# Hybrid mixer and mixture of experts: first expert's loads re-placed among the branch weights, last expert's sum moved out of its products

## The chip, the cores and the metric

One core of a Trainium2 chip runs the whole kernel. The metric is the device time in microseconds (us). TensorE (PE) multiplies matrices, VectorE (DVE) and ScalarE (ACT) work element by element, GpSimd (POOL) does a few side jobs, and SyncE (SP) issues nearly all loads, in its program order, to the core's 16 DMA engines.

## What is computed

256 tokens of width 1024 pass one decoder block: two token mixers (GLA and RWKV-7) run side by side, their outputs are projected, gated, added and projected once more, and a mixture of experts follows (32 experts, 4 for each token). A root-mean-square norm closes the block.

```python
h = rms_norm(x, norm_mix_g)
x = x + (g_a * (y_a @ w_branch_a) + g_b * (y_b @ w_branch_b)) @ w_out      # y_a: GLA, y_b: RWKV-7
t = rms_norm(x, norm_ffn_g)
logits = t @ router_w + router_b                 # top 4 of 32, softmax over the four
for e in experts:                                # on the tokens that chose e
    out = clamped_swiglu(t @ w1[e] + b1[e]) @ w2[e] + b2[e]
    y += gate * out
return rms_norm(x + y, norm_final_g)
```

All of it is float32. Each expert has 8 MB of first weights (`w1`) and 4 MB of second weights (`w2`), so all experts together are some 400 MB that have to come from memory.

## The kernel before

**Branch stage.** The weights after the mixers come as blocks of 1 MB, each 1024 rows by 256 columns: `wa` 0 to 3 (branch A) and `wb` 0 to 3 (branch B), alternating, and then `wo` 0 to 3 (output projection). They go through a ring `wring` of three slots, so SP issues a block's load once TensorE has finished the block three places earlier (`await_filled`). ACT makes the high part of a landed block (`branch_split`), DVE makes the rest (`split_branch`), and TensorE multiplies: 48 products for each pair of output tiles. After each `wo` block, DVE adds the two output tiles into the residual `xs` (L1525), and ACT takes their squares (L1047) for the norm that follows.

**Prefetch in the branch stage.** Between the block loads SP issues the loads of expert 0: four slabs of `w1` (0 to 3, 2 MB each) and four of `w2` (4 to 7, 1 MB each). The table `slabs_after` says after which block which slab is issued. Blocks `wb 1`, `wa 2`, `wb 2`, `wa 3`, `wb 3`, `wo 0` to `wo 3` have the slabs: none, 0, none, 1, none, 2, 3, (4, 5), (6, 7). After `wb 1` SP waits for both mixers' results and issues the router weights, the router bias and the norm gain. After `wo 2` it also issues eight small loads with the experts' biases `b1` and `b2` (L591, L592). They land in `b_raw`, which the trace calls `work`.

**Biases.** On ACT, after the squares of `wo 2`'s two tiles, `split_biases` waits for all eight bias loads and makes `b1f` and `b2f` (L1039, L1040). On DVE, after the additions of `wo 2`, `join_biases` waits for these and finishes them (L1516). Both stand in program order ahead of the additions and the squares of `wo 3`. After the last squares SP issues 4 MB more, the second weights of expert 1 (L600, tile `w2s_1`). From there the router's logits, the choice of four, the token gather (L2236) and the experts follow.

**Experts.** In the loop, TensorE works through one expert after another; a slab's buffer comes free when its products are done, and only then does SP issue that slab of the next expert. Products with `w1` are L2273, with `w2` L2318. The result is scaled and split on ACT (`eo_hi`, L1082) and DVE (`eo_lo`, L1626), scattered back to the token rows by four products for each half of the tokens (`spread`, L2357 and L2360), and DVE adds it to the sum `acc`, which is the same memory as `xs`.

**End.** For the last expert no DVE addition follows. Instead, half-way through its `w2` products, TensorE copies the sum into four banks of its accumulator by products with the identity (`keep_sum`, L2344), and the last scatter (`finish`) adds onto them. Two pairs of banks take part, `LAST_BANKS = (6, 1)`: banks 6 and 7 for token half 0, banks 1 and 2 for token half 1. ACT squares each half as soon as its scatter is done (L1102), takes the root (L1105), DVE inverts it (L1693) and writes the scaled result (L1694), and SP stores it.

Of the kernel before, what the change touches and what calls it, by code (L numbers as in the profile page):

```python
# [16 lines left out]
P = 128  # L17
T = 256
NT = T // P
# [194 lines left out]
def bass_hybrid_gla_rwkv7_moe_block(  # L214
# [8 lines left out]
    with ExitStack() as ctx:  # L223
        def sem(name):
            return ctx.enter_context(nc.semaphore(name))
# [296 lines left out]
            "wo": w_out[0].rearrange("(k p) n -> p k n", p=P),  # L522
        }

        ehot_ready, last_scattered = sem("ehot_ready"), sem("last_scattered")
        glu_half, lin_ready, gated_ready = sem("glu_half"), sem("lin_ready"), sem("gated_ready")

        FIRST_BANKS = (0, 3, bank_of[("log", 0)], bank_of[("log", 1)])
# [5 lines left out]
        def _(sp):  # L534
# [7 lines left out]
            def load_slab(i, n):  # L542

                e = i % E
                if n < W1_SLABS:
                    if not (isinstance(i, int) and i == 0):
                        sp.wait_ge(w1_used, (i - 1) * W1_SLABS + (n + 1))
                    sp.dma_start(w1d[:, n, :], w1v[bass.ds(e, 1), :, n, :].rearrange("a p c -> (a p) c")).then_inc(w1_in[n], 16)
                else:
                    k = n - W1_SLABS  # L550
                    if not (isinstance(i, int) and i == 0):
                        sp.wait_ge(w2_used, (i - 2) * 4 + (k + 1))
                    sp.dma_start(w2d[:, k, :], w2v[bass.ds(e, 1), :, k, :].rearrange("a p c -> (a p) c")).then_inc(w2_in[k], 16)

            first_spread = block_index[("wb", 1)]
            slabs_after = dict(zip(range(first_spread, len(blocks)), ((), (0,), (), (1,), (), (2,), (3,), (4, 5), (6, 7))))

            for n, (kind, it) in enumerate(blocks):
                if n >= WRING:

                    await_filled(sp, last_tile(*blocks[n - WRING]))
                if (kind, it) == ("wa", 0):
                    sp.wait_ge(whole, 2)
                    sp.dma_start(xs[:, :, :], x[0].rearrange("(a p) d -> p a d", p=P)).then_inc(x_in, 16)
                dst = wring[:, n % WRING]
                ready = w_in_ready[n % WRING]
                if kind in branch:
                    sp.dma_start(dst, branch[kind][:, :, 256 * it:256 * it + 256]).then_inc(ready, 16)
                elif kind == "qk":
                    sp.dma_start(dst[:, :, 0:P], win[:, :, C_Q + P * it:C_Q + P * it + P]).then_inc(ready, 16)  # L570
                    sp.dma_start(dst[:, :, P:2 * P], win[:, :, C_K + P * it:C_K + P * it + P]).then_inc(ready, 16)
                else:
                    first = {"lora": C_LORA, "lr": C_LR, "rk": C_RK, "rr": C_R, "rv": C_RV, "gv": C_V, "og": C_OG,
                             "ga": C_GA, "gb": C_GB}[kind] + 256 * it
                    width = RANK if kind == "lr" else 256
                    sp.dma_start(dst[:, :, 0:width], win[:, :, first:first + width]).then_inc(ready, 16)
                for slab in slabs_after.get(n, ()):
                    load_slab(0, slab)
                if n == first_spread:
                    sp.wait_ge(yA_ready, ITERS)  # L580
                    sp.wait_ge(yB_ready, ITERS)
                    sp.dma_start(rw[:, :, :], router_w[0].rearrange("(k p) e -> p k e", p=P)).then_inc(late_in, 16)
                    sp.dma_start(rb[:, :], router_b.broadcast_to([P, E])).then_inc(late_in, 16)
                    sp.dma_start(ffn_g[:, :], norm_ffn_g.broadcast_to([P, D])).then_inc(late_in, 16)
                if (kind, it) == ("wo", 2):

                    b1v = expert_b1[0].rearrange("e (b h c) -> h e b c", b=2, h=2)
                    b2v = expert_b2[0].rearrange("e (h c) -> h e c", h=2)
                    for n in range(4):
                        r = slice(E * n, E * n + E)  # L590
                        sp.dma_start(b_raw[r, 0:2, :], b1v[n // 2]).then_inc(bias_in, 16)  # L591
                        sp.dma_start(b_raw[r, 2, :], b2v[n // 2]).then_inc(bias_in, 16)  # L592
                if n == 1:
                    sp.dma_start(w2a2[0:64, :], rwkv_w2[0]).then_inc(lora_in, 16)
                    sp.dma_start(w2a2[64:128, :], rwkv_a2[0]).then_inc(lora_in, 16)
                    sp.dma_start(g2[:, :], rwkv_g2[0]).then_inc(lora_in, 16)
                    sp.dma_start(gup[:, :], gla_gate_up[0]).then_inc(lora_in, 16)
# [154 lines left out]
        def _(act):  # L752
# [345 lines left out]

            act.preload_act_table(ACT.Sqrt)
            for tt in range(NT):  # L1100
                act.wait_ge(last_scattered, tt + 1)
                act.activation(xg[:, tt, 0:4, :, :].rearrange("p k e s -> p (k e s)"), pairs[LAST_BANKS[tt]][:, :], ACT.Square,  # L1102
                               accum_out=stat[:, 10 + tt:11 + tt]).then_inc(last_sums, 1)
                act.wait_ge(last_sums, 2 * tt + 1)
                act.activation(stat[:, 12 + tt:13 + tt], stat[:, 10 + tt:11 + tt], ACT.Sqrt, bias=epsc[:, 0:1],  # L1105
                               scale=1.0 / D).then_inc(last_sums, 1)
# [3 lines left out]
        def _(dve):  # L1110
# [567 lines left out]
            dve.wait_ge(route_ready, 1)  # L1678
            most = dve.value_load(over[0:1, 0:1], min_val=0, max_val=T)
            with dve.If(most > SLOTS):  # L1680
                for tt in range(NT):
                    dve.wait_ge(last_scattered, tt + 1)
                    for h in range(2):
                        dve.tensor_copy(acc[:, tt, 512 * h:512 * h + 512], banks[LAST_BANKS[tt] + h][:, :]).then_inc(y_added, 1)
                for at in range(UNROLL):
                    expert(E + at, at)
                with dve.Fori(E // UNROLL + 1, PASSES * E // UNROLL) as turn:
                    for at in range(UNROLL):
                        expert(turn * UNROLL + at, at)
            dve.wait_ge(final_g_in, 16)  # L1690
            for tt in range(NT):
                dve.wait_ge(last_sums, 2 * tt + 2)
                link(dve.reciprocal(stat[:, 14 + tt:15 + tt], stat[:, 12 + tt:13 + tt]))  # L1693
                dve.scalar_tensor_tensor(out=fin[:, tt, :], in0=pairs[LAST_BANKS[tt]][:, :], scalar=stat[:, 14 + tt:15 + tt],  # L1694
                                         in1=final_g[:, :], op0=ALU.mult, op1=ALU.mult).then_inc(final_ready, 1)


# [1 line left out]
        def _(pe):  # L1699
# [582 lines left out]
            def expert(i, at, last_one=False):  # L2282
# [22 lines left out]
                    scatter(i - 1, 1)  # L2305
                pe.wait_ge(actT_ready, i + 1)
                for f in range(FF // P):
                    if last_one and f == FF // P // 2:
                        keep_sum(i)
                    q, half, b = f // 4, f // 2 % 2, f % 2  # L2310
                    w2 = w2s
                    if isinstance(i, int) and i == 1:
                        w2 = w2s_1
                        pe.wait_ge(w2_1_in, 2 * 16)
                    elif f % 2 == 0:
                        pe.wait_ge(w2_in[f // 2], 16 if first else i * 16)
                    for dh in range(2):
                        last = pe.matmul(banks[5][64 * dh:64 * dh + 64, :], actT[:, 2 * q + b, 64 * half:64 * half + 64],  # L2318
                                         w2[:, f, 512 * dh:512 * dh + 512], start=False, stop=(f == FF // P - 1))
                    if f % 2:  # L2320
                        if f == FF // P - 1:
                            last.then_inc(eo_done, 1)
                            pe.wait_ge(eo_done, i + 1)
                            if w2 is w2s:
                                pe.sem_inc(w2_used, 1)
                        elif w2 is w2s:
                            last.then_inc(w2_used, 1)

            def scatter(i, tt):

# [7 lines left out]
            def keep_sum(i):  # L2338

                pe.wait_ge(y_added, 4 * i)  # L2340
                pe.wait_ge(lin_ready, 2 * i + 2)
                for tt in range(NT):
                    for h in range(2):
                        pe.matmul(banks[LAST_BANKS[tt] + h][:, :], ident[:, :], acc[:, tt, 512 * h:512 * h + 512],  # L2344
                                  start=True, stop=False)

            def finish(n):

                pe.wait_ge(eo_ready, n)
                pe.wait_ge(selT_ready, n)  # L2350
                for tt in range(NT):
                    spread(tt, LAST_BANKS[tt], start=False).then_inc(last_scattered, 1)

            def spread(tt, bank, start=True):
                for dh in range(2):
# [63 lines left out]
```

## Time and profile before

| what | value |
|---|---|
| time, median of 3 runs (lowest to highest) | 1457.31 us (1457.1 to 1457.68) |
| time of the profiled execution | 1455.88 us |
| its span, first to last instruction | 1453.7 us |
| mean granted TensorE clock | 0.985 of full |
| TensorE matmul busy | 1309.4 us (90%) |
| DMA over the span | 315 GB/s mean; 422 to 434 GB/s in nearly every slice of the expert loop |
| chain that ended last, by engine | PE 44%, DMA 43%, DVE 6% |

Around the span lie 1455.88 - 1453.7 = 2.18 us. The times of the trace are counted from the start of the span. The branch stage ends near 497 us, the expert loop runs from 507 to 1442 us, and the rest is the end.

### The profile page before, as it was taken

How to read it: one execution, taken by the hardware profiler on the slowest of the kernel's cores; microseconds unless marked ns; L12 is line 12 of the kernel's file. 1: busy time of each engine (PE TensorE's matmuls, PEld its weight loads, DVE VectorE, ACT ScalarE, POOL GpSimd, SP SyncE). 2: the span in 40 equal slices, each digit the busy share in tenths (PEclk: the TensorE clock that was granted, in tenths of full speed). 3: DMA queues.
4: the chain of work that ended last, by engine and by line, in shares of the span. 5: the costliest groups of instructions: out<-in, count | busy, mean ns of one | idle time of the engine just before them, and what ended most of it. 6: DMA issues, size and time to landing. Idle time of an engine off the chain costs nothing.

```text
span 1453.7 us, 24021 instructions
## 1 busy us (share of the span) xinstructions
PE 1309.4 (90%) x9853; PEld 720.4 (50%) x9853; DVE 534.6 (37%) x1058; ACT 350.4 (24%) x639; POOL 192.6 (13%) x169
## 2 busy tenths in 40 slices
PE   6988989999999899999988988879988999889986
PEld 5977878887799633333333333223333333233332
DVE  7657675755366513223221322123221322122222
ACT  3644646555254411001000100001000100011001
POOL 2773563712120100000000000000000000000000
PEclk9999999999999899999999999999999999999998
DMA  5532313222279789999999999999999999999993
GB/s 170 153 117 82 96 61 88 64 81 64 73 242 377 262 357 408 413 424 427 426 425 425 424 427 425 425 422 426 426 426 424 425 426 427 424 424 427 426 425 131
DMA packets 92281, 457.70 MB, mean 315 GB/s; under 512 B 7451, under 2 KB 57731, under 8 KB 59411
## 3 DMA queue, kind: packets, MB, share of 16 engines
q1 hardware_dynamic: 91984, 456.13, 77.9%
q8 instruction: 83, 1.36, 0.4%
q14 instruction: 19, 0.16, 0.0%
q10 hardware_dynamic: 195, 0.05, 0.0%
HBM read 455.12 MB, written 1.05 MB: 314 GB/s over the span
## 4 chain that ended last, share of the span: by engine, by line
PE 44%; DMA 43%; DVE 6%; issue 2%; POOL 2%; ACT 1%; SPq 1%; ACTq 0%; DVEq 0%; PEldq 0%
DMA w1s<-in_expert_w_dram 42%; PE pair L2273 14%; PE bank L1767 5%; PE pair L1767 5%; PE bank L2318 4%; POOL w_lo L709 2%; DMA wring<-in_w_out_dram 1%; DVE mT L1386 1%; PE bank L2236 1%; DVE u L1208 1%; PE bank L2269 1%; PE pair L1765 1%; DVE u L1202 1%; PE pair L1915 1%; PE bank L1915 1%
## 5 line engine op out<-in xcount | busy, mean ns | idle before, releaser
L2273 PE MATMUL pair<-w1s,xg 128*64 128x512 f32 x2048 | 480.1, 603 | 75.0 <-DMA w1s<-in_expert_w_dram 65.7
L2273 PEld LDWEIGHTS pair<-w1s,xg 128*64 128x64 f32 x2048 | 140.2, 137 | 353.2 <-issue 253.1
L2318 PE MATMUL bank<-w2s,actT 128*64 128x512 f32 x1024 | 228.3, 598 | 0.0
L1615 DVE TENSOR_SCALAR ehot<-headones,same 128x128 fp32r<-128x128 f32 x33 | 9.5, 287 | 391.1 <-PE pair L2273 391.1
L709 POOL TENSOR_TENSOR w_lo<-wring,w_hi 128x512 fp32r<-128x512 f32 (+1 forms) x96 | 129.2, 1378 | 95.9 <-ACT w_hi L772 95.7
L2318 PEld LDWEIGHTS bank<-w2s,actT 128*64 128x64 f32 x1024 | 71.0, 137 | 141.2 <-issue 141.2
L1073 ACT ACTIVATE work<-work 128x512 f32<-128x512 f32 x32 | 20.2, 632 | 451.3 <-DVE work L1636 451.3
L1661 DVE TENSOR_TENSOR xs<-xs,pair 128x512 f32<-128x512 f32 x124 | 79.5, 682 | 114.4 <-PE pair L2360 114.4
L1626 DVE SCALAR_TENSOR_TENSOR eo_lo<-bank,slot_gate,eo_hi 128x512 fp32r<-128x512 f32 x32 | 24.0, 751 | 193.7 <-ACT eo_hi L1082 193.7
L1082 ACT ACTIVATE eo_hi<-bank,slot_gate 128x512 fp32r<-128x512 f32 x32 | 22.0, 688 | 289.9 <-PE bank L2318 289.9
L1767 PE MATMUL bank<-hT_hi,w_lo 128*128 128x256 f32 x184 | 52.8, 287 | 3.4 <-POOL w_lo L709 3.4
L1767 PE MATMUL bank<-hT_hi,w_hi 128*128 128x256 f32 x184 | 55.0, 299 | 0.6 <-DVE hT_lo L1169 0.6
L1767 PE MATMUL bank<-hT_lo,w_hi 128*128 128x256 f32 x184 | 51.4, 279 | 0.0
L2236 PE MATMUL bank<-sel,h_hi 128*128 128x256 f32 x140 | 38.8, 308 | 12.2 <-PE pair L2273 11.6
L772 ACT ACTIVATE w_hi<-wring 128x2048 fp32r<-128x2048 f32 (+1 forms) x26 | 47.9, 1847 | 3.6 <-DMA wring<-in_w_in_dram 3.6
L1767 PE MATMUL pair<-hT_hi,w_lo 128*128 128x256 f32 (+1 forms) x160 | 46.3, 289 | 2.0 <-POOL w_lo L709 2.0
L2236 PEld LDWEIGHTS bank<-sel,h_hi 128*128 128x128 f32 x140 | 27.9, 199 | 40.7 <-issue 40.0
L1767 PE MATMUL pair<-hT_hi,w_hi 128*128 128x256 f32 (+1 forms) x160 | 47.5, 297 | 0.0
L1767 PE MATMUL pair<-hT_lo,w_hi 128*128 128x256 f32 (+1 forms) x160 | 45.2, 283 | 0.0
L1465 DVE TENSOR_TENSOR w_lo<-wring,branch_hi 128x512 fp32r<-128x512 f32 x48 | 31.3, 712 | 22.6 <-ACT branch_hi L784 22.5
L1079 ACT ACTIVATE actT<-bank 128x512 f32<-128x512 f32 x32 | 19.1, 597 | 79.7 <-PE bank L2300 79.7
L1767 PEld LDWEIGHTS bank<-hT_hi,w_lo 128*128 128x128 f32 x184 | 34.7, 188 | 4.9 <-POOL w_lo L709 4.6
(516 smaller groups left out, 2059.2 us busy)
## 6 DMA issues: line engine op xcount, KB each, us to landing
w1s<-in_expert_w_dram SPq DMA_DIRECT2D x128, 2048.0 KB, 25.0
w2s<-in_expert_w_dram SPq DMA_DIRECT2D x124, 1024.0 KB, 23.1
wring<-in_w_in_dram SPq DMA_DIRECT2D x29, 1024.0 KB, 5.3
wring<-in_w_in_dram SPq DMA_DIRECT2D x8, 512.0 KB, 4.6
wring<-in_w_branch_a_dram SPq DMA_DIRECT2D x4, 1024.0 KB, 5.7
wring<-in_w_branch_b_dram SPq DMA_DIRECT2D x4, 1024.0 KB, 6.8
wring<-in_w_out_dram SPq DMA_DIRECT2D x4, 1024.0 KB, 9.6
w2s<-in_expert_w_dram SPq DMA_DIRECT2D x2, 2048.0 KB, 9.7
```

Of the source, the lines that this page charges most:

```text
L709: pool.tensor_tensor(lo[:, k:k + 2, :], slot[:, k:k + 2, :], hi[:, k:k + 2, :].bitcast(F32), ALU.subtract).then_inc(w_lo_ready, 1)
L772: act.activation(hi, slot, ACT.Copy).then_inc(w_hi_ready, 1)
L1073: act.activation(sgm, glu, ACT.Sigmoid, scale=1.702).then_inc(sgm_ready, 1)
L1082: act.activation(eo_hi[:, :], banks[5][:, :], ACT.Copy, scale=slot_gate[:, 0:1]).then_inc(eo_hi_ready, 1)
L1465: dve.tensor_tensor(lo[:, k:k + 2, :], slot[:, k:k + 2, :], hi[:, k:k + 2, :].bitcast(F32), ALU.subtract).then_inc(branch_lo_ready, 1)
L1626: dve.scalar_tensor_tensor(out=eo_lo[:, :], in0=banks[5][:, :], scalar=slot_gate[:, 0:1], in1=eo_hi[:, :].bitcast(F32), op0=ALU.mult, op1= ...
L1661: return dve.tensor_tensor(acc[:, n, 512 * h:512 * h + 512], acc[:, n, 512 * h:512 * h + 512], banks[bank + h][:, :], ALU.add)
L1767: last = pe.matmul(o, w[:, k, cols], h[:, k, :], start=first, stop=end_)
L1915: last = pe.matmul(view(names[hh], 4, CH)[tok[result[hh][h]], i, :], mats[left][tok[source[hh][h]], 4 * hh + i, :], mats[right][tok[source ...
L2236: last = pe.matmul(o[:, k, :], h[:, tt, f0:2 * P * part + 2 * P:2], sel[:, tt, :, :].rearrange("p e s -> p (e s)"), start=(tt == 0 and h i ...
L2273: last = pe.matmul(banks[1 + j // 2][64 * (j % 2):64 * (j % 2) + 64, :], x[:, k, :], w1s[:, k, 512 * j:512 * j + 512], start=False, stop=( ...
L2318: last = pe.matmul(banks[5][64 * dh:64 * dh + 64, :], actT[:, 2 * q + b, 64 * half:64 * half + 64], w2[:, f, 512 * dh:512 * dh + 512], sta ...
```

## The change

Expert 0's slabs are issued after other blocks: 0 after `wb 1` (behind the wait for the mixers' results), 1 after `wb 2`, 2 after `wb 3`, 3 after `wo 1`, and 4 to 7 all after `wo 3`. The router's weights, bias and gain are issued after `wa 2`. The eight bias loads are issued after `wo 3`, behind slabs 4 to 7. At the end, `keep_sum` stands behind the last expert's `w2` products and copies token half 0 alone; the scatter starts with half 1 into fresh banks, and DVE adds these to `acc` with two additions (`add_bank`). ACT waits for both halves' scatter before its first square, and reads half 1 from `acc`.

```diff
-            slabs_after = dict(zip(range(first_spread, len(blocks)), ((), (0,), (), (1,), (), (2,), (3,), (4, 5), (6, 7))))
+            slabs_after = dict(zip(range(first_spread, len(blocks)), ((0,), (), (1,), (), (2,), (), (3,), (), (4, 5, 6, 7))))
...
-                for slab in slabs_after.get(n, ()):
-                    load_slab(0, slab)
                 if n == first_spread:
                     sp.wait_ge(yA_ready, ITERS)
                     sp.wait_ge(yB_ready, ITERS)
+                for slab in slabs_after.get(n, ()):
+                    load_slab(0, slab)
+                if n == first_spread + 1:
                     sp.dma_start(rw[:, :, :], ...)
                     sp.dma_start(rb[:, :], ...)
                     sp.dma_start(ffn_g[:, :], ...)
-                if (kind, it) == ("wo", 2):
+                if (kind, it) == ("wo", 3):
...
             for tt in range(NT):                                    # ACT, the end
-                act.wait_ge(last_scattered, tt + 1)
-                act.activation(..., pairs[LAST_BANKS[tt]][:, :], ACT.Square, ...)
+                if tt == 0:
+                    act.wait_ge(last_scattered, NT)
+                    whole_row = pairs[LAST_BANKS[0]][:, :]
+                else:
+                    act.wait_ge(last_added, 2)
+                    whole_row = acc[:, 1, :]
+                act.activation(..., whole_row, ACT.Square, ...)
...
+            dve.wait_ge(last_scattered, 1)                          # DVE, the end
+            for h in range(2):
+                add_bank(1, h, LAST_BANKS[1]).then_inc(last_added, 1)
             dve.wait_ge(final_g_in, 16)
+            whole_rows = (pairs[LAST_BANKS[0]][:, :], acc[:, 1, :])
...
                 for f in range(FF // P):                            # PE, expert()
-                    if last_one and f == FF // P // 2:
-                        keep_sum(i)
...
+                if last_one:
+                    keep_sum(i)
...
                 pe.wait_ge(y_added, 4 * i)                          # keep_sum
-                pe.wait_ge(lin_ready, 2 * i + 2)
-                for tt in range(NT):
-                    for h in range(2):
-                        pe.matmul(banks[LAST_BANKS[tt] + h][:, :], ident[:, :], acc[:, tt, 512 * h:512 * h + 512],
-                                  start=True, stop=False)
+                for h in range(2):
+                    pe.matmul(banks[LAST_BANKS[0] + h][:, :], ident[:, :], acc[:, 0, 512 * h:512 * h + 512],
+                              start=True, stop=False)
...
-                for tt in range(NT):                                # finish
-                    spread(tt, LAST_BANKS[tt], start=False).then_inc(last_scattered, 1)
+                pe.wait_ge(lin_ready, 2 * n)
+                spread(1, LAST_BANKS[1]).then_inc(last_scattered, 1)
+                spread(0, LAST_BANKS[0], start=False).then_inc(last_scattered, 1)
```

A branch for the case that an expert has more than 64 tokens is changed to match.

## Rows read from the trace of the kernel before

**Rows 1.** The page: chain by engine; a group of instructions; a group of loads.
```profile
PE 44%; DMA 43%; DVE 6%; issue 2%; POOL 2%; ACT 1%; SPq 1%; ACTq 0%; DVEq 0%; PEldq 0%
...
L1661 DVE TENSOR_TENSOR xs<-xs,pair 128x512 f32<-128x512 f32 x124 | 79.5, 682 | 114.4 <-PE pair L2360 114.4
...
wring<-in_w_branch_a_dram SPq DMA_DIRECT2D x4, 1024.0 KB, 5.7
```

**Rows 2.** Chain that ended last, in order, 455 to 700 us: start, us, what.
```profile
469.72 14.73 DMA wring<-in_w_out_dram
...
675.04 22.45 DMA w1s<-in_expert_w_dram
```

**Rows 3.** SP's instructions: start, us, engine, line, what it issues.
```profile
421.16 0.53 SPq L582 DMA_DIRECT2D rw<-in_router_w_dram  x1
...
454.62 0.37 SPq L568 DMA_DIRECT2D wring<-in_w_out_dram  x1
...
460.27 0.37 SPq L568 DMA_DIRECT2D wring<-in_w_out_dram  x1
460.69 1.06 SPq L553 DMA_DIRECT2D w2s<-in_expert_w_dram  x2
461.78 3.51 SPq L591 DMA_DIRECT2D work<-in_expert_b_dram  x1
...
469.72 0.42 SPq L568 DMA_DIRECT2D wring<-in_w_out_dram  x1
470.59 4.96 SPq L553 DMA_DIRECT2D w2s<-in_expert_w_dram  x2
```

**Rows 4.** DMAs by stretch: length, PE, PEld, DVE, ACT, POOL busy, clock, DMA share, GB/s.
```profile
421.00:489.00 68.00, 62.00 (x509) 61.21 (x508) 41.47 (x83) 27.45 (x61) 4.57 (x7) 0.96 0.99 347
...
452.00:475.00 23.00, 22.56 (x189) 22.15 (x189) 15.50 (x33) 11.27 (x25) 1.51 (x3) 1.00 1.04 395
475.00:480.00 5.00, 4.84 (x43) 4.73 (x41) 1.01 (x2) 0.87 (x4) 1.39 (x2) 1.00 1.07 209
...
486.00:490.00 4.00, 4.00 (x19) 4.00 (x20) 3.15 (x6) 2.60 (x8) 1.43 (x2) 0.50 0.22 92
490.00:496.00 6.00, 6.00 (x51) 6.00 (x50) 3.80 (x7) 3.10 (x7) 1.87 (x3) 0.92 0.00 0
...
1430.00:1435.00 5.00, 5.00 (x18) 1.42 (x16) 2.00 (x5) 0.00 (x0) 0.00 (x0) 0.70 0.00 0
```

**Rows 5.** Tile `work`, 455 to 495 us: the eight bias loads, issue to landing.
```profile
DMA to landing us min/median/max: 10.6/11.1/14.2
```

**Rows 6.** TensorE around the last output block: start, us, line, operation, idle before.
```profile
479.23 0.61 PE L2169 MATMUL bank<-rw,h2T 128*128 128x32 f32 x4
485.25 0.55 PE L2186 MATMUL pair<-branch_hi,w_hi 128*128 128x256 f32 x1 [5.41 <-ACT branch_hi L784]
```

**Rows 7.** ACT, then DVE, after the last output block: start, us, line, operation.
```profile
488.94 1.04 ACT L1039 ACTIVATE b1f<-work 128x1024 fp32r<-128x1024 f32 x1
...
490.09 1.29 DVE L1516 SCALAR_TENSOR_TENSOR b1f<-b1f,low_rows,work 128x1024 fp32r<-128x1024 f32 x1 [0.87 <-ACT b1f L1039]
...
491.95 0.41 DVE L1525 TENSOR_TENSOR xs<-xs,pair 128x256 f32<-128x256 f32 x1
494.10 0.42 DVE L1525 TENSOR_TENSOR xs<-xs,pair 128x256 f32<-128x256 f32 x1 [1.73 <-PE pair L2192]
```

**Rows 8.** All engines in the last expert and the end: start, us, line, operation.
```profile
1435.18 3.70 PE L2344 MATMUL pair<-xs,ident 128*128 128x512 f32 x8
...
1438.82 3.65 PE L2318 MATMUL bank<-w2s,actT 128*64 128x512 f32 x16
...
1444.04 0.50 PE L2357 MATMUL pair<-eo_hi,selT 64*128 64x512 f32 x2 [1.57 <-DVE eo_lo L1626]
...
1444.84 0.39 PE L2360 MATMUL pair<-eo_lo,selT 64*128 64x512 f32 x2
1445.21 1.02 ACT L1102 ACTIVATE xg<-pair 128x1024 f32<-128x1024 f32 x1
```

More of the change, by code:

```diff
@@ L523, in bass_hybrid_gla_rwkv7_moe_block @@
         }
-        ehot_ready, last_scattered = sem("ehot_ready"), sem("last_scattered")
+        ehot_ready, last_scattered, last_added = sem("ehot_ready"), sem("last_scattered"), sem("last_added")
         glu_half, lin_ready, gated_ready = sem("glu_half"), sem("lin_ready"), sem("gated_ready")
@@ L1100, in _ @@
             for tt in range(NT):
-                act.wait_ge(last_scattered, tt + 1)
-                act.activation(xg[:, tt, 0:4, :, :].rearrange("p k e s -> p (k e s)"), pairs[LAST_BANKS[tt]][:, :], ACT.Square,
+                if tt == 0:
[4 more added lines that the diff above has]
+                    whole_row = acc[:, 1, :]
+                act.activation(xg[:, tt, 0:4, :, :].rearrange("p k e s -> p (k e s)"), whole_row, ACT.Square,
                                accum_out=stat[:, 10 + tt:11 + tt]).then_inc(last_sums, 1)
@@ L1680, in _ @@
             with dve.If(most > SLOTS):
-                for tt in range(NT):
-                    dve.wait_ge(last_scattered, tt + 1)
-                    for h in range(2):
-                        dve.tensor_copy(acc[:, tt, 512 * h:512 * h + 512], banks[LAST_BANKS[tt] + h][:, :]).then_inc(y_added, 1)
+                dve.wait_ge(last_scattered, 2)
+                for h in range(2):
+                    dve.tensor_copy(acc[:, 0, 512 * h:512 * h + 512], banks[LAST_BANKS[0] + h][:, :]).then_inc(y_added, 1)
+                for h in range(2):
+                    add_bank(1, h, LAST_BANKS[1]).then_inc(y_added, 1)
                 for at in range(UNROLL):
@@ L1689, in _ @@
                         expert(turn * UNROLL + at, at)
+                dve.wait_ge(last_scattered, 2 * NT)
+            dve.wait_ge(last_scattered, 1)
+            for h in range(2):
+                add_bank(1, h, LAST_BANKS[1]).then_inc(last_added, 1)
             dve.wait_ge(final_g_in, 16)
+            whole_rows = (pairs[LAST_BANKS[0]][:, :], acc[:, 1, :])
             for tt in range(NT):
@@ L1693, in _ @@
                 link(dve.reciprocal(stat[:, 14 + tt:15 + tt], stat[:, 12 + tt:13 + tt]))
-                dve.scalar_tensor_tensor(out=fin[:, tt, :], in0=pairs[LAST_BANKS[tt]][:, :], scalar=stat[:, 14 + tt:15 + tt],
+                dve.scalar_tensor_tensor(out=fin[:, tt, :], in0=whole_rows[tt], scalar=stat[:, 14 + tt:15 + tt],
                                          in1=final_g[:, :], op0=ALU.mult, op1=ALU.mult).then_inc(final_ready, 1)
@@ L2340, in keep_sum @@
                 pe.wait_ge(y_added, 4 * i)
-                pe.wait_ge(lin_ready, 2 * i + 2)
-                for tt in range(NT):
-                    for h in range(2):
-                        pe.matmul(banks[LAST_BANKS[tt] + h][:, :], ident[:, :], acc[:, tt, 512 * h:512 * h + 512],
-                                  start=True, stop=False)
+                for h in range(2):
+                    pe.matmul(banks[LAST_BANKS[0] + h][:, :], ident[:, :], acc[:, 0, 512 * h:512 * h + 512],
+                              start=True, stop=False)
             def finish(n):
@@ L2350, in finish @@
                 pe.wait_ge(selT_ready, n)
-                for tt in range(NT):
-                    spread(tt, LAST_BANKS[tt], start=False).then_inc(last_scattered, 1)
+                pe.wait_ge(lin_ready, 2 * n)
+                spread(1, LAST_BANKS[1]).then_inc(last_scattered, 1)
+                spread(0, LAST_BANKS[0], start=False).then_inc(last_scattered, 1)
             def spread(tt, bank, start=True):
```

## The prediction

> **What bounds the kernel now.** I read the page's chain by engine first: TensorE and the DMAs share the end almost evenly [rows 1]. The chain in order of time says where each holds. From 675.04 on, single loads of some 25 us are its pieces (the expert loop goes at the pace of the loads); before that it runs through TensorE back to the branch stage, and there stands one load with 14.73 us, that of block `wo 3` [rows 2]. So a change in the branch stage moves the loop's start, and the loop with it, unless the biases or the loads take the gain back. The end is a chain of its own.
>
> In the branch stage TensorE needs 460.27 - 454.62 = 5.65 us a block: SP's block issues come at that distance [rows 3]. `wo 3` could be issued when `wo 0` is done, 5.65 us after 460.27, at 465.9. It is issued at 469.72, because SP is still issuing slabs 4 and 5 (1.06 us) and eight biases: 3.51 us for the first, and (469.72 - 465.29) / 7 = 0.63 for each of the others [rows 3]. It then queues behind their data: for 5 us the DMA engines are full and move 209 GB/s in place of 395 [rows 4]. TensorE stands for 5.41 us and begins `wo 3` at 485.25, at half clock: the granted clock is 0.50 in 486 to 490, the lower of the two levels, 1.2 GHz [rows 4, 6].
>
> The biases themselves land 10.6 to 14.2 us after issue [rows 5], so by about 480, and nobody waits for them now: ACT takes them at 488.94 [rows 7].
>
> **The loads, step by step.** (1) `wo 3`'s issue goes from 469.72 to about 466, and two 1 MB slabs and the biases no longer lie ahead of it. What lies ahead is the rest of `wo 2`, 1 MB, some 3 us at 395 GB/s [rows 4], then its own 3 us: it lands near 473. TensorE finished the work before it at 479.23 + 0.61 = 479.84 [rows 6], so it runs on without the 5.41 us of idling, at full clock, and ends `wo 3` at 479.84 + 5.65 = 485.5. Before, the addition behind `wo 3`'s second tile began at 494.10 [rows 7]. By this step alone, 8 us would be won.
>
> (2) But the biases now go behind slabs 4 to 7, the last of all that the stage loads. No byte is added or taken away, and the queue is full from 421 on: 68 us at a share of 0.99 [rows 4]. The data ended near 487 to 488, since 486 to 490 has a share of 0.22 and after 490 nothing moves [rows 4]. What ends last is now the biases. Bounds for their landing: with no gap in the queue, 68 x 0.99 = 67.3 us of work at the share of 1.04 that 452 to 475 shows [rows 4] take 64.7 us, which gives 485.7. At the other end SP is held up. Two slabs took 4.96 us to issue at 470.59 and the first bias 3.51 [rows 3]; four slabs like these from 466.3 on, then 3.51 and seven of 0.63, end at 484.1, and the shortest landing, 10.6 [rows 5], gives 494.7. I take 487.5, near the old end of the data: unless it is held up, SP has issued everything by 466.3 + 2 x 1.06 + 8 x 0.63 = 473.5, long before the queue runs dry, and the bytes are the same.
>
> (3) Who waits for that. ACT reaches `split_biases` after `wo 2`'s squares, near 480, and waits. Behind it on ACT stand the root's table and `wo 3`'s squares; DVE waits in `join_biases`, and behind it stand `wo 3`'s additions. From ACT's start on the biases (488.94) to the addition of tile 0 (491.95) lie 3.01 us, and tile 1 follows after 0.44, so it comes 3.45 us behind the biases [rows 7]. In the kernel before, 494.10 - 3.45 = 490.65 is thus the landing at which nothing would be lost or won. At 487.5 the gain is **3.15 us**, not 8; from 485.7 it is 4.95; at 494.7 it is a loss of 4.05.
>
> (4) TensorE now idles after `wo 3`, from about 486.6 (with a transpose and router products behind 485.5) to 491.4. It did so for 5.41 us before, and the clock was at 0.50 afterwards [rows 4, 6]. Transposes and the last router products then run at the lower level: two groups like that at 479.23, 0.61 us each at full clock [rows 6], cost at most 1.2 us more, and nothing if the clock holds. I take **0.5 us**. The Trainium skill ("TensorE: Matmul & The Clock Gate", section "Why this matters for your kernels") warns against idle gaps between bursts because the clock falls back; the gap in this trace agrees, and the rule speaks against moving a wait ahead of sparse work. Taken in full it would make the sum 0.7 us worse.
>
> (5) The slabs' other places. Slab 0 goes ahead of `wa 2`, slabs 1 and 2 ahead of `wa 3` and `wo 0`: each such block lands up to 2 MB, 5.3 us at 395 GB/s [rows 4], later. A block lands 5.7 us after issue [rows 1] and has two blocks' time, 11.3 us [rows 3], less the first split on ACT and DVE, pieces of 128x512 such as DVE passes in 0.68 [rows 1], so some 1.4. So 11.0 stands against 9.9: up to 1.1 us of TensorE stall at each of three blocks, 0 to 3.3 us. This is hidden: TensorE would end `wo 3` at 488.8 at worst, and the addition waits for the biases until 490.95. If the biases came early, that cover would be gone. The mixers' results, waited for ahead of slab 0 now, were there by 421.16, when SP issued the router's weights behind the same wait [rows 3]: nothing. Router weights, bias and gain come one block later and are used tens of us later: nothing. `wo 1` to `wo 3` have less ahead of them. The 4 MB for expert 1 are issued after the last squares and move with them.
>
> **The end, step by step.** (6) `keep_sum`'s eight products lie between the two halves of the last `w2` products, which would go on at 1435.18 and go on at 1438.82 [rows 8]: **3.64 us** off the chain. The loads for them have all come: the DMA engines stand still from 1430 to 1435 [rows 4]. (7) Four products stay, behind the last `w2` product: half of 3.70, 1.85 us. They lie beside ACT's and DVE's split of the result, for which TensorE waits 1.57 us [rows 8]: 0.28 us stick out. Without that cover they would cost 1.85. (8) ACT's first square waits for both scatters. Before, it began at 1445.21, just when the second scatter ended (1444.84 + 0.39 = 1445.23) [rows 8], so the new wait costs about what (7) delays, and a semaphore's hop. Together 0.35. (9) DVE's two additions, 0.68 each [rows 1], begin when the first scatter ends, 0.6 us before the second, and end 0.8 us into ACT's first square of 1.02: hidden; the second square is ready only after it and its root. Were they late, it would be by no more than their 1.36. The moved waits on `lin` and `y_added` are long met. Net: 3.64 - 0.35 = **3.3 us**, bounds 2.0 to 3.7.
>
> **Sum.** 3.15 - 0.5 + 3.3 = 5.95 us off the profiled execution: 1455.88 to 1449.9. That execution lay 1.43 us below the median of the runs, 1457.31, so the median I forecast is **1451.4 us**. Bounds: with 4.95 + 3.7, 1448.7; with the biases late by step 2's bound (-4.05 - 1.2 + 2.0), 1460.6, of which I hold most for unlikely.
>
> **Rivals.** A, the biases overtake: being small, they land before 482 in spite of their place. Then only TensorE's end of `wo 3` counts: the addition comes at 486.0, 8.1 us earlier; with (5) half exposed 6.6, with the end 9.9: 1447.4. For it: only 0.8 MB. Against: they took 11 us each although only two slabs and some blocks lay ahead [rows 5], so I give it 0.10. The Trainium skill ("DMA: Bandwidth & Descriptors", section "Queues, rings and completion order") says that each DMA engine takes one queue's descriptors in ring order; all these loads are SP's, and the 11 us agree. By that rule the biases come last and this rival falls.
>
> B, only the end counts: the biases land near 490.6 (a completion that comes 3 us after the data, or a dip in the queue), or the loop swallows the earlier start. Against the latter: the queue is empty from 490 on [rows 4] and the chain before 675 has no load [rows 2]. Then 1457.31 - 3.3 = 1454.0.
>
> C, slower: SP's bias issues are held until the slabs' data have gone, as the first was held for 3.51 us and slab 7 for most of 4.96 [rows 3]. The slabs' data end some 4.5 us before 487.5, at 483; 3.51 + 7 x 0.63 = 7.9 us of issue give 490.9. A landing alone in the queue takes between nothing and 10.6 us [rows 5], in the middle 5.3: 496.2, so 5.55 + 0.5 lost, 3.3 won, 1460.1. The kernel is slower once the biases land after 490.65 + 3.3 - 0.5 = 493.4. For it: the two long issues. Against: slabs need little of SP when it was not held (1.06 for two) and `wo 3` was issued in 0.42 with all that in flight [rows 3].
>
> **How the numbers follow.** Forecast 0.63, A 0.10, B 0.16, C 0.11. The range is 1447.8 to 1456.2: it reaches over the forecast and B, and leaves most of A and C out, about 2 in 10. 0.2% is 2.9 us, about what a measurement here can tell from no change: faster means below 1454.4. Faster: 0.63 x 0.95 + 0.10 + 0.16 x 0.6 = 0.79; slower, above 1460.2: 0.11 x 0.5 = 0.06; the same: 0.15.
>
> **What would show it.** In the trace of the changed kernel: `wo 3`'s load issued near 466 and TensorE without the 5.41 us ahead of it; in its place a wait of ACT (L1039) for the biases of some 6 us, ending near 487.5; the addition of `wo 3`'s second tile near 491; the first expert products 2.6 us earlier; the last `w2` products as 32 in a row, and four products of `keep_sum` in the gap before the scatter. I am wrong if ACT does not wait there (A), if the wait ends past 493 (C), or if products and end shift by different amounts (B).

## The result, and the profile after

The changed kernel takes 1453.21 us (median; 1452.11 to 1456.62) beside 1457.24 for the kernel before on the same chip: a ratio of 0.9975, 95% interval 0.9964 to 0.9986. It is faster, by some 3.6 us; forecast were 1451.4 us and a sum of 5.95 us. Its profiled execution took 1452.61 us with a span of 1450.2, where before it was 1455.88 with 1453.7. So some 2.4 us of the sum did not come. The profile tells which.

The loads first: SP's instructions of the changed kernel (start, us, engine, line, what it issues), which answer to [rows 3].

```profile
460.67 7.42 SPq L568 DMA_DIRECT2D wring<-in_w_out_dram  x2
468.13 2.38 SPq L553 DMA_DIRECT2D w2s<-in_expert_w_dram  x4
470.55 0.67 SPq L592 DMA_DIRECT2D work<-in_expert_b_dram  x1
...
475.41 0.58 SPq L593 DMA_DIRECT2D work<-in_expert_b_dram  x1
```

The x2 are `wo 2` and `wo 3` (one row joins both and the time between them); the issue of `wo 3` takes 0.37 us and ends at 468.09. Then four slabs in 2.38 us, and the last bias is issued at 475.41. None of these issues is held as the first bias and slab 7 were in [rows 3]: the longest takes 0.75 us. That `wo 3` goes out at 467.72 and not near 466 is TensorE's doing, for whose end of `wo 0` SP waits. ACT could begin the split of `wo 0` only at 458.70, where it began at 454.91 before:

```profile
458.70 2.20 ACT L785 ACTIVATE branch_hi<-wring 128x512 fp32r<-128x512 f32 x4 [5.14 <-DMA wring<-in_w_out_dram]
```

Slab 2 now stands ahead of that block, which lands 9.7 us after its issue; before, 5.9 us after. TensorE waits 0.56 us behind that split. Its router products behind `wo 2`, at 479.23 in [rows 6], begin at 480.07; counted from the issue of `wb 1` in each execution that is 1.06 us later.

ACT and DVE behind the last output block (start, us, line, operation, idle time before it and who ended it), which answer to [rows 7]:

```profile
487.65 1.06 ACT L1040 ACTIVATE b1f<-work 128x1024 fp32r<-128x1024 f32 x1 [7.15 <-DMA work<-in_expert_b_dram]
...
488.81 1.28 DVE L1522 SCALAR_TENSOR_TENSOR b1f<-b1f,low_rows,work 128x1024 fp32r<-128x1024 f32 x1 [8.12 <-ACT b1f L1040]
490.01 0.74 DVE L1522 SCALAR_TENSOR_TENSOR b2f<-b2f,low_rows,work 128x512 fp32r<-128x512 f32 x1
490.67 0.87 DVE L1531 TENSOR_TENSOR xs<-xs,pair 128x256 f32<-128x256 f32 x2
```

ACT now waits 7.15 us for the biases and has them at 487.65. The second tile's addition is over at 491.54; in [rows 7] it was over at 494.10 + 0.42 = 494.52. That is 2.98 us won. TensorE from there to the first expert products, against [rows 6]:

```profile
487.06 0.61 PE L2181 MATMUL bank<-rw,h2T 128*128 128x32 f32 x4
491.69 1.09 PE L2169 MATMUL pair<-ident,xs 128*128 128x128 f32 x4 [4.02 <-DVE xs L1531]
...
493.28 1.04 PE L2181 MATMUL bank<-rw,h2T 128*128 128x32 f32 x4
...
495.84 3.76 PE L2215 MATMUL pair<-xs,ident 128*128 128x512 f32 x4
...
506.88 4.20 PE L2285 MATMUL pair<-w1s,xg 128*64 128x512 f32 x16
```

The 5.41 us ahead of `wo 3` are gone, and 4.02 us of idling stand behind it. What follows runs more slowly: a group of router products takes 1.04 where the one at 487.06 takes 0.61. The first expert products begin at 506.88, and before at 507.26: only 0.38 us earlier. The stretches of [rows 4] in the changed kernel (same columns; the clock is the third number from the end):

```profile
421.00:489.00 68.00, 65.89 (x552) 65.05 (x550) 41.12 (x84) 28.72 (x62) 4.98 (x7) 1.00 0.97 347
486.00:490.00 4.00, 1.67 (x16) 1.56 (x14) 1.19 (x1) 2.33 (x3) 0.00 (x0) 1.00 0.02 7
490.00:496.00 6.00, 4.31 (x21) 4.34 (x22) 3.47 (x9) 3.97 (x8) 1.78 (x3) 0.58 0.49 149
496.00:508.00 12.00, 11.63 (x37) 7.82 (x38) 8.04 (x26) 4.29 (x6) 0.00 (x0) 0.50 0.76 320
```

TensorE is granted 0.50, the lower level of 1.2 GHz, all the way from 496 to 508. In the kernel before these last two stretches were granted 0.92 [rows 4] and 0.72:

```profile
496.00:508.00 12.00, 10.84 (x47) 7.27 (x48) 8.91 (x29) 6.48 (x8) 0.00 (x0) 0.72 0.98 391
```

Last, the end (all engines), which answers to [rows 8]:

```profile
1430.88 7.09 PE L2328 MATMUL bank<-w2s,actT 128*64 128x512 f32 x32
...
1438.12 1.96 PE L2354 MATMUL pair<-xs,ident 128*128 128x512 f32 x4 [0.16 <-PE bank L2328]
...
1438.73 0.75 DVE L1632 SCALAR_TENSOR_TENSOR eo_lo<-bank,slot_gate,eo_hi 128x512 fp32r<-128x512 f32 x1 [5.74 <-ACT eo_hi L1083]
...
1440.34 0.39 PE L2371 MATMUL pair<-eo_lo,selT 64*128 64x512 f32 x2
...
1441.25 1.02 ACT L1108 ACTIVATE xg<-pair 128x1024 f32<-128x1024 f32 x1 [0.55 <-PE pair L2371]
...
1442.77 1.28 DVE L1667 TENSOR_TENSOR xs<-xs,pair 128x512 f32<-128x512 f32 x2 [3.29 <-issue]
...
1444.09 1.06 ACT L1108 ACTIVATE xg<-xs 128x1024 f32<-128x1024 f32 x1 [1.40 <-DVE xs L1667]
```

The 32 products run unbroken. But DVE's two additions begin at 1442.77, though the first scatter is done at 1440.73, and ACT's second square waits 1.40 us for them.

### The profile page after: what moved, and what is told of

The parts are those of the page before. It is cut to its first block, busy times and chain, and to the rows that moved or that the text cites. A ratio compares the mean times of both kernels' runs of the same rounds, so it can differ in the third digit from the quotient of the medians.

```text
span 1450.2 us, 24014 instructions
## 1 busy us (share of the span) xinstructions
PE 1306.8 (90%) x9849; PEld 721.0 (50%) x9849; DVE 534.1 (37%) x1060; ACT 350.3 (24%) x639; POOL 193.2 (13%) x169
## 3 DMA queue, kind: packets, MB, share of 16 engines
q8 instruction: 83, 1.36, 0.4%
## 4 chain that ended last, share of the span: by engine, by line
PE 45%; DMA 42%; DVE 7%; issue 2%; POOL 2%; ACT 1%; SPq 1%; PEldq 0%; DVEq 0%; ACTq 0%
DMA w1s<-in_expert_w_dram 40%; PE pair L2285 15%; PE bank L1779 5%; PE pair L1779 5%; PE bank L2328 4%; POOL w_lo L710 2%; DVE mT L1392 1%; PE bank L2248 1%; DMA work<-in_expert_b_dram 1%; DVE u L1214 1%; DMA wring<-in_w_out_dram 1%; PE bank L2281 1%; PE pair L1777 1%; DVE u L1208 1%; PE pair L1927 1%
## 5 line engine op out<-in xcount | busy, mean ns | idle before, releaser
L2248 PE MATMUL bank<-sel,h_hi 128*128 128x256 f32 x140 | 39.6, 313 | 11.8 <-PE pair L2285 11.6
L2248 PE MATMUL bank<-sel,h_lo 128*128 128x256 f32 x140 | 36.5, 292 | 0.2 <-DVE h_lo L1554 0.2
```

What stands on the lines that cost most here:

```text
L2248: last = pe.matmul(o[:, k, :], h[:, tt, f0:2 * P * part + 2 * P:2], sel[:, tt, :, :].rearrange("p e s -> p (e s)"), start=(tt == 0 and h i ...
```

## The experiments

Two things are to be explained: why 2.98 us at the addition become 0.38 at the products, and what the end gave. Theory 1: TensorE's clock falls while it waits for the biases, and the sparse work behind runs at the lower level. Its rivals: the slabs' new places hold the stage up, the second weights (slabs 4 to 7) come late, or the loop takes the gain.

Profiled executions reach the branch stage up to 3.6 us apart, for the work ahead of it is not equally fast each time; so this table compares distances inside one execution, in us, worked out from starts and durations in each kernel's trace. The last two columns are times, each ratio to the kernel before on the same chip. A: from the issue of branch block `wb 1` to the first expert products. B: the last part of A, from the end of `wo 3`'s second addition. C: from the first expert products to the last expert's `w2` products. D: from there to the end of the last scaling of the output.

```
kernel        A      B      C       D      median   ratio (95%)
before        86.57  12.74  922.96  19.94  1457.24  1
changed       86.41  15.34  924.00  16.20  1453.21  0.9975 (0.9964 to 0.9986)
e_front       85.97  14.52  923.87  18.54  1456.96  0.9999 (0.9990 to 1.0009)
e_tail        86.57  12.72  924.24  16.38  1454.34  0.9977 (0.9968 to 0.9986)
e_warm        84.09  12.61  922.08  16.94  1450.88  0.9960 (0.9946 to 0.9973)
e_biasfirst   78.87  12.28  924.23  16.17  1447.30  0.9933 (0.9919 to 0.9946)
e_bias_old    78.69  12.27  923.52  17.65  1449.37  0.9938 (0.9924 to 0.9953)
e_early       86.44  15.34  923.28  16.69  1455.20  0.9984 (0.9975 to 0.9992)
e_petail      85.67  14.56  924.29  15.44  1453.50  0.9969 (0.9959 to 0.9980)
e_best        78.15  11.58  922.56  15.43  1447.17  0.9930 (0.9917 to 0.9943)
```

**e_front and e_tail** split the change: the loads' part alone with the old end, and the new end alone with the old loads.

> The loads' part of the change alone; the end is as before. Theory 1 (the clock): the additions come 3.0 us earlier (491.1 for 494.1), but TensorE's idling in the wait for the biases leaves its granted clock at 0.50 until 508, and the first expert products come only 0.4 us earlier: 1456.9, a time within 0.1% of before. Rival (the prediction's sum): the clock costs 0.5 us, the loop starts 2.65 us earlier, 1454.6.

> The end's part of the change alone; the loads are issued as before. Prediction: 3.3 us faster, 1453.9. From the trace of the changed kernel, in which the time from the last first-weight slab's landing to the end of the span is 28.8 us where it was 33.2: up to 4.4 us faster, 1452.8, of which some 0.9 us is the clock in the last products and need not come each time. If the loads' part carried the gain: 1457.

The loads' part alone wins nothing that its interval shows: 0.9999. Its additions end at 492.84, a B of 14.52 follows instead of 12.74, and A is only 0.60 shorter. The end alone has the whole gain of the change: 0.9977 beside 0.9975, which is 3.4 us with an interval of 2.0 to 4.7. What it is made of is read from D. In the kernel before, D holds an incident: the first sixteen `w2` products of the last expert took 5.03 us there, at a clock of 0.70 [rows 4], and the same sixteen took 3.65 in e_front. So the fair pair is e_front's 18.54 beside the changed kernel's 16.20: 2.34 us. It is one pair of executions, and the interval of the times holds both 2.34 and 3.4.

**e_warm** keeps the changed kernel's loads and end, and gives TensorE idle products into a free bank for the pause:

```diff
+            free = bank_of["out", 2, 0]
+            pe.wait_ge(drained[free], fills[free])
+            for _ in range(5):
+                pe.matmul(banks[free][:, :], ident[:, :], xs[:, 0, 0:512], start=True, stop=True)
             turn_x(3)
```

> The changed kernel with five idle products (128x512, identity) on TensorE behind the router products, in the 4.0 us in which it waits for the biases. Theory 1 (the clock): the granted clock stays at 1.00 in that wait, the way from the second addition to the first expert products takes 13.2 us as in the kernel before, not 15.8, and the time falls by 2.6 us to 1450.6. Rival 2 (the loop takes up whatever the start gains, or the way is long for another reason): no change, 1453.2.

TensorE in e_warm, then two of its stretches:

```profile
488.97 4.54 PE L2221 MATMUL bank<-xs,ident 128*128 128x512 f32 x10
493.35 0.60 PE L2169 MATMUL pair<-ident,xs 128*128 128x128 f32 x4
...
495.78 1.96 PE L2215 MATMUL pair<-xs,ident 128*128 128x512 f32 x4
```

```profile
490.00:496.00 6.00, 6.00 (x30) 3.72 (x29) 4.57 (x9) 4.29 (x9) 1.78 (x3) 1.00 0.24 38
496.00:508.00 12.00, 9.61 (x44) 6.13 (x45) 7.95 (x26) 5.59 (x8) 0.00 (x0) 0.86 0.90 374
```

The biases land no earlier, and no load or wait is moved; only the clock is another, 1.00 in 490 to 496 and 0.86 in 496 to 508. B falls from 15.34 to 12.61, the time to 1450.88 (the two intervals of the ratios still overlap). Theory 1 holds: in the traced execution of the changed kernel the fallen clock costs 2.7 us against e_warm. It is not the same in each execution: e_front and e_petail, with the same loads, lie 1.9 above e_warm. The mean clock granted over B goes with its length in all ten: 1.00 and 11.58 us in e_best, 0.92 and 12.3 in e_biasfirst and e_bias_old, 0.86 to 0.88 and 12.6 to 12.7 in e_warm and e_tail, 0.76 and 12.7 in the kernel before, 0.62 and 14.5 in e_front and e_petail, 0.50 and 15.34 in the changed kernel and e_early.

**e_biasfirst and e_bias_old** leave the slabs at their new places and move the biases: behind `wo 3` but ahead of slabs 4 to 7, and back to their old place behind `wo 2`.

The first moves the block of bias loads above the slabs of the same turn, the second changes its condition:

```diff
+                if (kind, it) == ("wo", 3):
...
                 for slab in slabs_after.get(n, ()):
                     load_slab(0, slab)
...
-                if (kind, it) == ("wo", 3):
```

```diff
-                if (kind, it) == ("wo", 3):
+                if (kind, it) == ("wo", 2):
```

> The changed kernel with the eight bias loads issued behind the last output block but ahead of slabs 4 to 7. Theory 1 (the wait for the biases holds the additions): the biases land near 479 to 481, ACT does not wait 7.15 us for them, the second addition of the last block comes near 486.8 instead of 491.1, and TensorE has no pause of 4.0 us; with 13.2 us from there the expert products start near 500 for 506.9, and the time falls by 4.3 to 7 us, to between 1446.3 and 1449. Rival 2 (the loop takes up whatever the start gains): the start moves, the time stays at 1453.2. Rival 3 (slabs 4 to 7, now last, come too late for expert 0's second weights): a wait on TensorE near 525.

> The changed kernel, with the biases issued at their old place, behind wo 2 and ahead of wo 3; the slabs keep their new places. Theory 1 (the whole of the front's lost gain hangs on the biases being last in the queue and on the clock that falls while TensorE waits for them): ACT finds the biases there, wo 3 is issued at 470 or later and lands before 482, and the second tile's addition comes near 488 to 489, the time is 1447 to 1449. Theory 2 (the slabs' new places themselves hold the stage up): as the changed kernel, 1453.

ACT, DVE and TensorE in e_biasfirst, to the first expert products:

```profile
481.96 1.04 ACT L1040 ACTIVATE b1f<-work 128x1024 fp32r<-128x1024 f32 x1
...
488.07 0.42 DVE L1531 TENSOR_TENSOR xs<-xs,pair 128x256 f32<-128x256 f32 x1 [2.48 <-PE pair L2204]
...
500.77 4.35 PE L2285 MATMUL pair<-w1s,xg 128*64 128x512 f32 x16
```

Its stretch behind the additions:

```profile
490.00:496.00 6.00, 4.65 (x27) 3.15 (x26) 4.83 (x17) 5.24 (x6) 0.00 (x0) 1.00 0.98 363
```

ACT takes the biases without a wait, the addition waits for TensorE's last product and for nothing else, the clock is 1.00 behind it, and A is 78.87, 7.5 us shorter than in the changed kernel. Slabs 4 to 7, issued last now, delay nobody, and C is as in the others. The median is 5.9 us below the changed kernel's. e_bias_old gives the same A, 78.69, with the slabs where the change put them; its median is 2.07 us higher, of which the incident at the end, seen again in its profile (32 `w2` products in 8.52 us instead of 7.09), would account for 1.43; whether its other executions had it is not known, and its interval overlaps that of e_biasfirst. The slabs' new places do cost something on the way: from the issue of `wb 1` to the router products behind `wo 2` TensorE takes 59.54 us in e_bias_old and 59.72 in e_biasfirst, 59.60 in the changed kernel, but 58.54 in the kernel before and 58.83 in e_tail. This 1 us is within their A, and for all that the new places, the router's loads one block later among them, are worth some 7.5 us once the biases don't stand last; the rivals fall.

**e_early and e_petail** are for the end. e_early moves DVE's two additions ahead of its branch on the overflow count; e_petail has TensorE keep the sums of both tiles behind the 32 products, with DVE adding nothing and ACT squaring both tiles as in the kernel before. DVE's part of e_early, and TensorE's of e_petail:

```diff
+dve.wait_ge(last_scattered, 1)
+for h in range(2):
+    add_bank(1, h, LAST_BANKS[1]).then_inc(last_added, 1)
 dve.wait_ge(route_ready, 1)
 most = dve.value_load(over[0:1, 0:1], min_val=0, max_val=T)
 with dve.If(most > SLOTS):
...
-dve.wait_ge(last_scattered, 1)
-for h in range(2):
-    add_bank(1, h, LAST_BANKS[1]).then_inc(last_added, 1)
```

```diff
...
-spread(1, LAST_BANKS[1]).then_inc(last_scattered, 1)
 spread(0, LAST_BANKS[0], start=False).then_inc(last_scattered, 1)
+keep_sum(1)
+spread(1, LAST_BANKS[1], start=False).then_inc(last_scattered, 1)
```

> The changed kernel, with DVE's two additions at the end moved ahead of its branch on the overflow count. Theory 1 (the additions come late because the branch stands between the first scatter and them): they begin when the first scatter is done, near 1440.6 as the changed kernel's profile has its times, ACT's second square follows the first without its 1.40 us of wait, and the time falls by up to 1.4 us, 1453.2 to 1451.8. Theory 2 (DVE spends the 3.3 us on the branch wherever it stands): the additions are early, but the branch is then passed only behind them and DVE's last scaling comes some 0.5 to 1 us later than in the changed kernel; the time stays or grows to 1454.

> The changed kernel's loads; at the end its 32 unbroken products, but both tiles' sums kept by TensorE behind them (two times four products... in halves: two for tile 0, its scatter, two for tile 1, its scatter), and ACT and DVE as in the kernel before, so that DVE adds nothing. Theory 1 (DVE's late additions hold the second square by 1.40 us): ACT's second square follows the first directly, and with some 0.5 us for the two more products the time is about 1.0 us below the changed kernel, 1452.2. Theory 2 (the four products more stick out fully, 1.4 us, as nothing hides them): as the changed kernel, 1453.2.

DVE and ACT at the end of e_early:

```profile
1443.69 1.28 DVE L1668 TENSOR_TENSOR xs<-xs,pair 128x512 f32<-128x512 f32 x2 [1.29 <-PE pair L2374]
...
1445.31 0.29 ACT L1112 ACTIVATE stat<-stat,epsc 128x1 f32<-128x1 f32 x1
1445.51 1.04 ACT L1109 ACTIVATE xg<-xs 128x1024 f32<-128x1024 f32 x1
...
1447.60 0.16 DVE L1708 RECIPROCAL stat<-stat 128x1 f32<-128x1 f32 x1 [2.62 <-ACT stat L1112]
```

The additions now begin when the first scatter is done, and the second square follows at once. But the reciprocal waits 2.62 us, and not for the root named: that was over at 1445.60. What lies there is the read of the overflow count and the branch on it, which have no busy record; when the additions were moved ahead of it, the pause stayed with the branch. Theory 2 holds: D grows by 0.49, and nothing is won (by the medians 1455.20; the interval touches the changed kernel's). The same stands in the kernel before, at the same place:

```profile
1446.36 0.29 ACT L1105 ACTIVATE stat<-stat,epsc 128x1 f32<-128x1 f32 x1
...
1447.29 0.16 DVE L1693 RECIPROCAL stat<-stat 128x1 f32<-128x1 f32 x1 [3.30 <-ACT stat L1105]
```

The root was over at 1446.65, 0.64 us ahead of the reciprocal. There the branch lay beside ACT's square; in the changed kernel it lies ahead of the additions. Whether the register read or the jump takes the time was not tried. The DMA rows show one load of instructions (queue q8, 0.02 MB) inside this pause in nine of the ten executions and two in e_warm, whose pause is the longest; that DVE waits for it is not shown.

e_petail's second square, at its end:

```profile
1445.98 1.02 ACT L1103 ACTIVATE xg<-pair 128x1024 f32<-128x1024 f32 x1 [1.14 <-PE pair L2361]
```

It waits for TensorE instead, 1.14 us, where theory 1 expected no wait. D is 0.76 shorter than in the changed kernel; the two medians can't be told apart (1453.50 with 0.9969 beside 1453.21 with 0.9975).

**e_best** puts e_biasfirst's loads and e_petail's end together.

> Biases behind wo 3 but ahead of slabs 4 to 7, and the end with both sums on TensorE. If the two effects add: 1447.3 less 1.0, 1446.3, some 11 us below the kernel before. If the front's gain is taken back in the loop when the end changes: 1448 or more.

It takes 1447.17 us, some 10 us less than the kernel before. A and D are about those of its two parts, 78.15 and 15.43. Beside e_biasfirst's 1447.30 the shorter end does not show in the medians, so the 1446.3 that was expected if the effects add is neither borne out nor ruled out.

## Why the forecast was right in its sign and too large in its sum

- **Steps (1) to (3) held.** The issue of `wo 3` came 1.7 us later than step (1) had it (467.72 for 466), but TensorE ran on without the 5.41 us; the biases landed at 487.65 where step (2) took 487.5; the addition came 2.98 us earlier where step (3) had 3.15. Rival A fell: at the end of the queue the biases took 11.6 to 13.0 us to land, in e_biasfirst, with the four slabs behind them, 4.3 to 5.3. Of the order of a queue, the Trainium skill ("DMA: Bandwidth & Descriptors", section "Queues, rings and completion order") says that one queue's descriptors are taken in ring order on each DMA engine; these landings agree. Rival C fell too: SP was not held behind `wo 3`.
- **Step (4) failed.** The clock was given 0.5 us, bounds 0 to 1.2, from two groups of products behind the pause. The lower level did not end with them: in the changed kernel it held until the first expert products, and B grew by 2.60 us. In e_front, where the clock was 1.00 for a while in between (502 to 504) and 0.50 again in 506 to 508, B grew by 1.78. In the kernel before the pause came ahead of `wo 3`, and in the six microseconds from 490 on the clock was back at 0.92 [rows 4]; now the pause comes behind it, with nothing but sparse work to follow. The whole way to the products should have been priced at the lower level. The Trainium skill ("TensorE: Matmul & The Clock Gate", section "Why this matters for your kernels") warns of such gaps; the trace agrees, and the rule was weighed with a price of 0.5 us where 1.8 to 2.6 came. The sign set for this, first expert products 2.6 us earlier, came as 0.38.
- **Step (5) held.** The stall came, some 1.1 us in its bounds of 0 to 3.3, most of it where `wo 0` landed late, and the wait for the biases hid it. In e_biasfirst and e_bias_old that cover is gone and it counts. With the biases early, e_biasfirst took 1447.30, beside the 1447.4 that rival A had for early biases; that is partly chance, as the terms were a front of 7.7 and an end of 2.4 instead of 6.6 and 3.3.
- **Steps (6) to (8) held about.** `keep_sum` left the chain: from the first to the last `w2` product the changed kernel takes 3.77 us less than e_front, where 3.64 was forecast. From the last `w2` product to the scatter it was 2.0 us after 1.57 before, and the square began 0.07 later behind it: 0.5 against the 0.35 forecast.
- **Step (9) failed.** The additions were taken as hidden: "Were they late, it would be by no more than their 1.36." They were late, by 1.40: DVE still had its branch to pass, which the step has no term for. Part of that came back behind it, since DVE's first scaling no longer held up its second reciprocal; some 0.9 us stayed. D, beside e_front's, is 2.34 us shorter and not 3.3, within the bounds of 2.0 to 3.7.
- **In sum**, 5.95 was forecast: 2.65 for the front and 3.3 for the end. The front gave 0.16 (column A), the end 2.34. The measured 3.6, with an interval of some 2.0 to 5.2, holds their 2.5. By the times the end gave more, e_tail's 3.4, so how much of it is missing is less sure than that the front's is. Rival B's time, 1454.0, comes nearest to the result, but by neither of its mechanisms: the landing was not late, and C, 922.08 to 924.29 in all these kernels, shows no cost of the change that its own scatter would not hide. Its sign, products and end shifting by different amounts, tells nothing apart, as the forecast itself has 2.65 and 5.95. The execution against which the sum was set had 1.4 us of the incident in its end, which no term has. That the result lies in the range owes something to its width: both misses went the same way.

## What to carry to other kernels

Here a wait moved ahead of sparse TensorE work took the clock with it: price all the work up to the next dense stretch at the lower level, or give TensorE something to do in the pause. Put the small load that somebody waits for ahead of the large loads that nobody waits for yet; here its place in the queue decided over some 7.5 us on the way to the first expert products, and 6 us of the time. Before work is moved onto an engine that is "free", look at its instructions without a busy record, branches above all: an idle time whose named releaser had long been done can be such a place.

## What the runs showed that was not expected

- The clock did not come back on the kernel's own idle products in this place: the four of line L2215 took 3.76 us at the lower level and 1.96 in e_warm, and the clock stayed at 0.50 after them in the changed kernel and in e_early. In e_front and e_petail, behind the same 3.76 us, it was 1.00 for some 3 us and then 0.50 again; why one or the other is open.
- DVE stands still at its branch on the overflow count, behind the last expert, wherever that is placed, with nothing recorded as busy: 2.62 us in e_early, 3.29 in the changed kernel, 4.02 in e_warm.
- The last expert's `w2` products ran partly at the lower level in two of these ten profiles (5.03 instead of 3.65 us for sixteen before, 8.52 instead of 7.09 for thirty-two in e_bias_old), once with the old loads and once with the new: a profile's end can carry 1.4 us that no edit explains.
